# Order of the two outcomes of TensorE's branch on spilled rows, in both expert layers

## The diff under test

TensorE's block for the usual outcome (no spilled row) stands in front of the block for the other. Both blocks hold what they held, with the same conditions. The branches of the other engines stay as they were.

```diff
@@ moe(l, then=None), TensorE
                 settled(pe, l)
 
+            with pe.If(spills == 0):
+                late_groups(True)
+                if then:
+                    then()
             with pe.If(spills != 0):
                 late_groups(False)
                 rounds()
-                if then:
-                    then()
-            with pe.If(spills == 0):
-                late_groups(True)
                 if then:
                     then()
```

## The program it belongs to

```python
def hier_moe(h, w_rg, b_rg, w_re, b_re, w_gate, w_up, w_down):
    ...
    gates = jnp.einsum('tk,tke->te', top_w, jax.nn.one_hot(expert_id, N_EXPERTS, dtype=f32))
    out = jnp.zeros(t.shape, f32)
    for e in range(N_EXPERTS):
        hid = jax.nn.silu(t @ w_gate[e]) * (t @ w_up[e])
        out = out + gates[:, e:e + 1] * (hid @ w_down[e]).astype(f32)
    return out.astype(h.dtype).reshape(B, L, D)

def reference(x, meta_tokens, ...):
    ...
    for i in range(DEPTH):
        hn = rms_norm(h, norm_mix[i])
        h = h + (mla_mixer(hn, ...) if i % N_MIXERS == 0 else gla_mixer(hn, ...))
        h = h + hier_moe(rms_norm(h, norm_ffn[i]), ...)
    return h[:, N_META:N_META + S]
```

## Baseline

| | |
|---|---|
| median of 3 runs | 679.11 us (678.63 to 681.05) |
| span of the profiled execution | 678.5 us |
| TensorE matmuls busy | 630.3 us (93%) |
| VectorE busy | 231.4 us (34%) |
| ScalarE busy | 128.5 us (19%) |
| HBM read | 232.15 MB |
| HBM traffic, mean over the span | 344 GB/s |
| instruction queue q8 | 37 packets, 0.61 MB |

### Its profile

One profiled execution on the slowest core, in us unless ns is written; L12 is line 12 of the kernel. 1 busy time (PEld: TensorE's weight loads), 2 busy tenths in 40 slices (PEclk: granted clock), 3 DMA queues, 4 the chain that ended last, 5 costly groups with the idle time before them and its releaser, 6 DMA issues.

```text
span 678.5 us, 9528 instructions
## 1 busy us (share of the span) xinstructions
PE 630.3 (93%) x4125; PEld 342.0 (50%) x4125; DVE 231.4 (34%) x486; ACT 128.5 (19%) x284; POOL 50.9 (8%) x73
## 2 busy tenths in 40 slices
PE   7999999999999997999899999999999998688677
PEld 6744876455445445345368645654644442323323
DVE  2136864145221120121055996431721121201102
ACT  2145763111010000100023323221221000000001
POOL 1134100000000000000030710010000000000000
PEclk8999999999999996999999999999999999979789
DMA  9910492949999999999992416979899999999996
GB/s 354 380 46 1 190 426 84 422 183 379 427 431 431 437 431 424 429 427 424 427 437 93 185 63 258 394 309 433 345 411 443 426 428 428 426 430 433 432 418 245
DMA packets 12831, 233.89 MB, mean 345 GB/s; under 512 B 1648, under 2 KB 3184, under 8 KB 3952
## 3 DMA queue, kind: packets, MB, share of 16 engines
q1 hardware_dynamic: 12368, 233.02, 81.8%
q10 hardware_dynamic: 416, 0.18, 0.1%
HBM read 232.15 MB, written 1.05 MB: 344 GB/s over the span
## 4 chain that ended last, share of the span: by engine, by line
PE 79%; DMA 15%; another core or an unknown queue 2%; ACT 1%; issue 1%; DVE 1%; SPq 0%; DVEq 0%
PE ps L1069 14%; PE ps L725 8%; PE ps L819 8%; PE ps L1293 7%; DMA mem<-in_experts 7%; DMA rows<-in_experts 7%; PE ps L1084 6%; PE ps L1110 6%; PE ps L906 4%; PE ps L1281 4%; PE ps L856 3%; PE ps L811 2%; PE ps L846 1%; DMA mem<-in_mla_w_in 1%
## 5 line engine op out<-in xcount | busy, mean ns | idle before, releaser
L1069 PE MATMUL ps<-mem,hT 128*32 128x512 f32 x896 | 107.9, 625 | 16.7 <-DMA mem<-in_experts 16.5
L2038 DVE TENSOR_TENSOR mem<-mem,ps 128x256 f32<-128x256 f32 x16 | 9.7, 608 | 181.1 <-ACT mem L1552 181.1
L1069 PEld LDWEIGHTS ps<-mem,hT 128*32 128x32 f32 x896 | 28.4, 114 | 81.0 <-issue 58.9
L819 PE MATMUL ps<-mem,rows 128*128 128x128 f32 x480 | 63.2, 290 | 5.3 <-issue 4.9
L819 PEld LDWEIGHTS ps<-mem,rows 128*128 128x128 f32 x480 | 58.6, 201 | 13.0 <-issue 10.7
L725 PE MATMUL ps<-mem,hT 128*128 128x512 f32 x128 | 57.5, 598 | 0.0
L1110 PE MATMUL ps<-hT,mem 128*128 128x512 f32 x120 | 55.7, 606 | 0.3
L1084 PE MATMUL ps<-mem 128*32 128x512 f32 x368 | 42.0, 595 | 5.8 <-ACT mem L1556 5.1
L2033 DVE TENSOR_TENSOR hT<-ps,gn 128x512 f32<-128x512 f32 x32 | 22.1, 691 | 51.7 <-PE ps L811 34.7
L1110 PEld LDWEIGHTS ps<-hT,mem 128*128 128x128 f32 x120 | 21.5, 189 | 33.4 <-issue 33.4
L725 PEld LDWEIGHTS ps<-mem,hT 128*128 128x128 f32 x128 | 23.5, 190 | 26.9 <-issue 26.8
(11 more groups left out here) (362 smaller groups left out, 761.2 us busy)
## 6 DMA issues: line engine op xcount, KB each, us to landing
mem<-in_experts SPq DMA_DIRECT2D x33, 4096.0 KB, 29.4
mem<-in_experts SPq DMA_DIRECT2D x12, 2048.0 KB, 29.3
rows<-in_experts SPq DMA_DIRECT2D x6, 4096.0 KB, 31.2
mem<-in_gla_parts SPq DMA_DIRECT2D x3, 4096.0 KB, 13.4
rows<-in_experts SPq DMA_DIRECT2D x4, 2048.0 KB, 34.3
mem<-in_mla_o SPq DMA_DIRECT2D x1, 4096.0 KB, 29.8
mem<-in_experts SPq DMA_DIRECT2D x4, 1024.0 KB, 6.0
mem<-in_gla_parts SPq DMA_DIRECT2D x2, 2048.0 KB, 44.3
```

The lines of the kernel that those rows point to most:

```text
L819: mm = pe.matmul(spot(k), rows[:, k * P:(k + 1) * P], Sg[:, i, :], start=first and k % HK == 0, stop=not first, skip_group_check=True)
L1069: mm = pe.matmul(ps[32 * j:32 * j + 32, 2, :], xe[:, k, 32 * j:32 * j + 32], w[:, c, j, :], start=k == 0, stop=k == KD - 1)
```

## Timing with the edit

New time over old: 1.0068, so slower.

The changed kernel took 683.99 us, the median of 4 runs (683.16 to 685.59), beside 679.68 us for the kernel before. The ratio is 1.0068, with a 95% interval of 1.0049 to 1.0087: slower by 4.6 us by the ratio, 3.3 to 5.9 us by its interval.

A forecast was written before the change was run, and what follows sets the result against it. The weight stream, not TensorE, was taken to set the pace where the change acts. Nothing gained there, +2.4 us from closing branches, less some tenths from the expert layers, gave about +2: 681.2 us, 8 in 10 between 678.4 and 685.0.

The forecast's parts named there:

- The entering jumps: TensorE's taken branches over the unusual outcome in both expert layers: removing them gains 0 us, at most 1 us.
- Two far branches: After TensorE's last matmul, taken over both layers' unusual outcomes, where it fell through before; end at 680.9 against 678.5 us.
- about 2.7 us each: Price of each closing branch, leaning to the cheap side of 1.73 to 4.18 us because the queues are nearly empty.
- The lower bound of 1.73 us: Cheaper TensorE idle gap, from the second layer, used as a closing branch's price; two would end at 679.0 us.
- The sum: End of program: two closing branches from about 675.5 us, 680.9 with TensorE's exit against 678.5: +2.4 us, finally about +2.
- Within 0.5%: Whole kernel: time changes by no more than 0.5%, chance 0.58; slower by more 0.35, faster by more 0.07.

## Afterwards

### Why the prediction was right in its mechanism and too low in one term

The main cause: with the usual outcome in front, TensorE's sequencer has to pass over two large blocks of code after its last matmul, one for each expert layer, and the program ends only when it has arrived. In the changed kernel's trace the two branches take 4.15 and 4.92 us, from 672.4 us to 681.5 us. The first ends at 676.6 us, just before the last store has landed (676.9 us); the second holds the end of the program from there on. The kernel got slower by 4.6 us (683.99 us, ratio 1.0068, 1.0049 to 1.0087).

Point by point:

- The entering jumps are hidden by the weight stream; 0 us gained, at most 1 us. Right. With all branches taken out the kernel took 679.71 us, a ratio of 1.0008 (0.9992 to 1.0025), although the sequencer had spent 6.7 and 5.9 us in those two jumps. In the first expert layer TensorE's wait for weights grew from 1.5 to 7.7 us instead, with the DMA engines at a share of 1.00 to 1.01 in its trace from 175 us to 342 us.
- Two far branches are added at the end, and the final wait for TensorE's sequencer exposes them. Right. That wait went from 0.2 to 4.8 us. With the new order in the first or the second layer alone, so with one closing branch, the time barely moved (ratios 1.0008 and 1.0024), with two it was 1.0068, with a third added 1.0147. With the two branches kept but each over one matmul, they took 0.21 and 0.23 us and the ratio was 1.0029. The branches cost by what they reach beyond the last store.
- They take about 2.7 us each, as the queues are nearly empty at the end. This is the step that was off, in size. The first took 4.15 us while the DMA engines moved 129 GB/s, the second 4.92 us at 7 GB/s, and the jumps in the middle 6.7 and 5.9 us at over 400 GB/s. A far branch was shorter away from the weight stream, but not by half, and the one beside idle DMA engines was the longer of the two. The lower bound of 1.73 us for a branch was read from the wrong row: it is the time for which TensorE stood idle in the second layer. The sequencer was in that branch for 5.9 us, of which 4.3 us lay under matmuls that were already queued. The sum with the right price: the branches start at 672.4 us in the changed kernel's trace and take 9.1 us, which gives 681.5 us, for a span of 681.9 us.
- Within 0.5% with a chance of 0.58, slower by more with 0.35. The second, held for less likely, came true, at 0.68%. The range of 678.4 to 685.0 us held the 683.99 us; the likeliest value, 681.2 us, was 2.8 us low. With 4.5 us for each branch the same sum, from 675.5 us, would have given a span of 684.5 us. That is 6.0 us more than before, where the timed runs lost 4.6 us. The two branches took 9.1 us where 5.4 us were allowed, 3.7 us short, and some of that miss was made up by luck, as the rest of the sum came out lower.
- The difference in the profiled spans (3.4 us) is smaller than what the tail lost (2.3 to 8.3 us, 6.0 us). 2.6 us come from the last addition being earlier in the changed kernel's trace. Half of that is no effect of the change: the first 40 matmuls on the latent projection took 9.41 us in the changed kernel's execution and 11.09 us in the other (granted clock 1.00 and 0.96 from 0 to 40 us), long before the code differs, and TensorE was 1.3 us ahead when it reached the first branch. The rest, 1.3 us over both expert layers, isn't a gain that the timed runs confirm: with no branch at all the ratio stays at 1.0008. Single executions of the kernel before lay between 678.25 and 681.96 us.

The chain of waits does not show this loss. It is followed back from the last addition and ends there, in both profiles (starts and lengths, kernel before, then changed kernel):

```profile
675.80 0.42 DVE rows L2062
676.22 0.00 DVEq L122
```

```profile
673.18 0.42 DVE rows L2062
673.60 0.00 DVEq L122
```

By that view the changed kernel is 2.6 us faster. The span, the waits of SyncE and the sequencer's branch records show that it isn't.

The Trainium skill says on its page "Runtime: NRT & Kernel Launch", in "Instruction fetch mechanics", that a taken branch to a target outside the window already fetched must wait until the target's page has come by DMA. The runs agree: over one matmul a branch took 0.21 to 0.36 us, over a large block 4.15 to 4.92 us. One or two packets of the instruction queue start within each of the long ones, and none within the short ones. The Trainium skill's page "Advanced Engine Details and Errata", in "Control Flow Timing", puts a compare-and-branch at about 108 ns. The branches that were not taken took 63 to 92 ns here, below that figure, and those taken over one matmul 207 to 358 ns, above it.

What stays open: the kernel with two closing branches over one matmul each came out at 1.0029 (1.0013 to 1.0046) and again at 1.0022 (1.001 to 1.0033). Its branches account for at most 0.6 us and lay ahead of the last store. Some 1 to 1.5 us of it, and with it perhaps of the other variants, have no shown cause. The last store is a part of the tail that varies: it lands 1.9 to 2.1 us behind the last addition in three traces without far closing branches and 3.6 us in the fourth, 3.3 to 3.5 us in all four traces with them. Why is not shown, nor whether it costs a kernel with one such branch anything.

### What to carry to other kernels

Putting the usual outcome first doesn't remove the far branch, it moves it behind the block; look at what runs beside it in either place. Here it moved from a stage that waits for weights anyway, where 12.6 us of it cost nothing that the timed runs show, to the end of the program, where nothing was left to cover the second of two. Read a branch's price from the sequencer's own record and not from the engine's idle time, and price the exit of each engine as well as its last instruction: in these runs the program ended with its slowest sequencer.

### What the runs showed of the hardware that was not expected

- A taken branch over a large block took 4.15 to 4.28 us with the DMA engines at a share of 0.37 to 0.39 (123 to 129 GB/s), 4.66 to 4.92 us with nearly idle ones (0.04 to 0.05, 7 GB/s), and 5.9 to 6.8 us with full ones (0.95 to 1.00, over 400 GB/s). So most of it isn't the queueing behind other transfers.
- Its price hardly depends on what it passes: 4.92 us over 600 plain matmuls, 4.15 to 4.28 us over the second layer's block for spilled rows, and 4.15 to 4.92 us over that of the first, with a whole second layer in it.
- For each such branch at the end, the instruction queue moved two packets of 16 KB more from 672 us on (0.03 MB for one, 0.07 MB for two, 0.10 MB for three). One or two of them start within each branch.
